# Moving the low halves of four input-projection weight blocks from VectorE to GpSimd, with the queues of ScalarE and VectorE reordered around them

## The chip, the cores and the metric

The kernel runs on one core of a Trainium2 chip. The metric is the device time of one execution in microseconds (us), the median of several runs. Engines are named as the profile names them: PE is TensorE's matrix unit, PEld its weight load, DVE is VectorE, ACT is ScalarE, POOL is GpSimd, and SP is SyncE, which only issues transfers here. Each engine works through its own instruction list in order, and engines meet only through semaphores, so a waiting instruction holds up everything behind it on its engine.

## The reference, cut to what matters

Two layers (DEPTH = 2) over 1024 tokens of width 1024. In each layer one projection feeds three kinds of mixers; their outputs are normalised by head, projected back and added to x, and a SwiGLU block follows.

```python
h = rms_norm(x, norm_mix_g[l])
proj = h @ w_in[l]                                   # 1024 -> 2304
q, k, v, z_b, x_c = jnp.split(proj, splits, axis=-1)
mix_a = neighbourhood_attention(q, k, v, rpb[l])      # 8 heads of 64
mix_b = spatial_gating(z_b, ...)                      # gelu, layer norm, 128x128 mixing
mix_c = fourier_mix(x_c)                              # real part of a 2-D DFT
mix = head_rms_norm(concat([mix_a, mix_b, mix_c]), head_norm_g[l])
x = x + mix @ w_out[l]
h = rms_norm(x, norm_ffn_g[l])
x = x + (silu(h @ w_gate[l]) * (h @ w_up[l])) @ w_down[l]
```

## The kernel before, in words

**High and low halves.** Matmuls run on a rounded 32-bit format (fp32r). For accuracy every operand is held as a rounded high half, made by ACT as a copy (`w_hi`, `in_n_hi`, ...), and a low half, made by a subtraction raw minus high (`w_lo`, `in_n_lo`, ...). `split3` (lines 2181 to 2185) issues three matmuls for each product of tiles: high by high, low by high, high by low. The low half overwrites the raw values in place, so nobody may still need the raw values then.

**The input projection.** It is done as fourteen block products in the order of `IN_PRODUCTS` (line 61), numbered n = 0 to 13 here. Each has four PSUM banks (j = 0 to 3) and four contraction steps (k = 0 to 3), and two weight pieces of 128x1024 (i = 0, 1), the second needed from k = 2 on. The products are a seven-product scheme for 2x2 blocks: some operands are sums or differences of input blocks (`in_n` is made by `differences` from three blocks of x, `later_differences` makes others from it), and some weight pieces are sums of up to three blocks. Those are loaded by SP and then completed by POOL, whose transfers add to what lies in SBUF (`add_term`, line 798). n = 4 and n = 5 take two such additions. The finished sums of n = 4 and n = 5 are also stored to HBM (`store_sum`, line 558) for the last two products; the low half of those pieces waits for that store (`s2_stored`).

**Who empties a bank.** A product that shares banks with an earlier one waits until that one has been taken out (`tap`): n = 0, 1 by ACT, n = 2, 3 by DVE, n = 4 to 9 mostly by ACT. Product n = 4 waits bank by bank for DVE's `tap(3, j)`. After n = 1, PE runs the Fourier mixer's position transform, five parts a = 0 to 4 for each of two halves f. In the second half, part a = 2 reuses a bank and waits for ACT's first copy into `dft_t` (line 1080), and ACT makes that copy only after all sixteen `norm` operations of DVE (`x_normed`), since the two share memory. Then come banks 0 and 1 of n = 2, the channel transform, banks 2 and 3, n = 3, and so on.

**Before the change**, DVE makes all low halves of the input weights (`block_lo`, line 1537), POOL makes none of them: there it computes the powers for the norms (`pow`, lines 813, 815, 822, 828, 832), and issues the additions. In the output projection POOL makes the low halves (`piece_lo`, line 787), so both ways are in the profile.

**Start of attention.** Attention runs over 64 pairs of tile and head, two at a time. `scores(i)` on PE waits until `logits` of DVE has taken out the pair before (`l_made`). Interleaved are the turning of the probabilities (`turn_probs`), `values`, and eight `turn_batch` that turn the outputs of the other two mixers; the batches of the gating mixer wait for `head_scale(1, MB)` on DVE, which needs a reduction on DVE (`head_norm`) and then a power on POOL (line 832). The query halves of the second row block, `q_hi` on ACT and `query_rest(0, c)` on DVE, are needed from `scores(4)` on.

Order of everything is written out by hand; there is no scheduler.

## Time and profile before

| | before |
|---|---|
| median of 3 runs | 2042.94 us (2042.37 to 2043.64) |
| the profiled execution, its own time | 2042.94 us |
| its span (first to last instruction) | 2041.1 us |
| PE busy | 2011.0 us (99%) |
| DVE busy | 1538.0 us (75%) |
| ACT busy | 902.7 us (44%) |
| POOL busy | 208.8 us (10%) |
| mean granted clock of PE | 0.993 |

The span is 1.8 us less than the execution's time; that part lies before and after the instructions. Times in the rows are counted from the span's start. Layer 0 runs its input projection at 36 to 208 us, and layer 1 does the same some 1006.9 us later. A row of the timeline gives start, duration, engine, line, operation and tiles, the count if several of one kind were merged, and in brackets how long the engine had been idle and what ended that. Instructions on DVE and ACT overlap a little, so four in a merged row tell the pace better than the duration of one.

### The profile page before, as it was taken

The numbers are of one execution on the slowest core, as the hardware profiler recorded it, in microseconds if no ns is written. First come the engines' busy times: TensorE is split into PE (matmuls) and PEld (weight loads), VectorE is DVE, ScalarE is ACT, GpSimd is POOL, SyncE is SP. The second block draws the span as 40 slices with busy tenths as digits, with TensorE's granted clock in tenths as the row PEclk, the third lists the DMA queues.
The fourth block names the chain that finished last, engine by engine and source line by source line (L and its number), as shares of the span: only waits on it lengthen the run. The fifth ranks groups of instructions, "written<-read, shape, count | busy, mean of one in ns | idle before, by whom it ended". The sixth has DMA issues, their size and how long they took to land.

```text
span 2041.1 us, 28134 instructions
## 1 busy us (share of the span) xinstructions
PE 2011.0 (99%) x10156; PEld 1672.7 (82%) x10156; DVE 1538.0 (75%) x2519; ACT 902.7 (44%) x1611; POOL 208.8 (10%) x146
## 2 busy tenths in 40 slices
PE   7999999999999999999999999999999999999998
PEld 7888788888888888888898877888888888888887
DVE  7846864799878778787877488647997877878877
ACT  6453773443333333444644547634433333334443
POOL 1221233200000000000013121531000000000000
PEclk9999899999999999999999998999999999999999
DMA  7965744125333337633478667331253333383333
GB/s 238 215 165 154 225 149 145 47 88 174 126 107 109 99 103 263 193 95 97 119 207 202 154 179 228 135 129 42 104 171 128 109 102 100 109 324 104 96 95 124
DMA packets 131560, 293.70 MB, mean 144 GB/s; under 512 B 13024, under 2 KB 18016, under 8 KB 131168
## 3 DMA queue, kind: packets, MB, share of 16 engines
q1 hardware_dynamic: 105760, 242.63, 36.5%
q0 software_dynamic: 10880, 20.97, 6.1%
q10 hardware_dynamic: 14784, 28.31, 3.8%
q8 instruction: 82, 1.34, 0.3%
q14 instruction: 54, 0.44, 0.1%
HBM read 232.62 MB, written 59.24 MB: 143 GB/s over the span
## 4 chain that ended last, share of the span: by engine, by line
PE 90%; DVE 6%; ACT 2%; issue 2%; ACTq 0%; POOL 0%; DMA 0%; DVEq 0%
PE bank L2183 27%; PE bank L2185 27%; PE bank L2184 27%; PE bank L2385 2%; PE bank L2404 2%; PE bank L2334 2%; DVE s_lo L1429 1%; DVE t_lo L1847 0%; PE bank L2297 0%; ACT h_hi L880 0%; PE bank L2426 0%; PE bank L2313 0%; PE bank L2419 0%; ACT s_hi L953 0%; DVE h_lo L1754 0%
## 5 line engine op out<-in xcount | busy, mean ns | idle before, releaser
L2183 PE MATMUL bank<-t_hi,s_hi 128*128 128x512 f32 (+1 forms) x1336 | 517.7, 387 | 0.7 <-DVE hid_cu L1960 0.4
L2184 PE MATMUL bank<-t_lo,s_hi 128*128 128x512 f32 (+1 forms) x1336 | 517.1, 387 | 0.0
L2185 PE MATMUL bank<-t_hi,s_lo 128*128 128x512 f32 (+1 forms) x1336 | 517.1, 387 | 0.0
L2183 PEld LDWEIGHTS bank<-t_hi,s_hi 128*128 128x128 f32 x1336 | 251.1, 188 | 52.2 <-DVE hid_cu L1960 1.3
L2185 PEld LDWEIGHTS bank<-t_hi,s_lo 128*128 128x128 f32 x1336 | 251.1, 188 | 50.8
L2184 PEld LDWEIGHTS bank<-t_lo,s_hi 128*128 128x128 f32 x1336 | 251.1, 188 | 50.5
L2183 PE MATMUL bank<-b_hi,s_hi 128*128 128x512 f32 x528 | 206.3, 391 | 0.1
L2185 PE MATMUL bank<-b_hi,s_lo 128*128 128x512 f32 x528 | 205.8, 390 | 0.0
L2184 PE MATMUL bank<-b_lo,s_hi 128*128 128x512 f32 x528 | 205.7, 390 | 0.0
L953 ACT ACTIVATE s_hi<-w_u 128x512 fp32r<-128x512 f32 x142 | 89.6, 631 | 232.8 <-PE bank L2185 175.6
L953 ACT ACTIVATE s_hi<-w_down 128x512 fp32r<-128x512 f32 x154 | 97.3, 632 | 200.2 <-PE bank L2185 199.5
L1429 DVE TENSOR_TENSOR s_lo<-w_down,s_hi 128x512 fp32r<-128x512 f32 x154 | 107.6, 698 | 75.2 <-ACT s_hi L953 75.1
L953 ACT ACTIVATE s_hi<-w_g 128x512 fp32r<-128x512 f32 x142 | 89.4, 630 | 163.7 <-PE bank L2185 104.8
L791 POOL TENSOR_TENSOR w_lo<-w_raw,w_hi 128x1024 fp32r<-128x1024 f32 x34 | 84.3, 2494 | 689.2 <-ACT w_hi L893 577.4
L893 ACT ACTIVATE w_hi<-w_raw 128x1024 fp32r<-128x1024 f32 x91 | 93.0, 1053 | 64.0 <-DMA w_raw<-in_win 46.8
L2183 PEld LDWEIGHTS bank<-b_hi,s_hi 128*128 128x128 f32 x528 | 99.2, 188 | 21.2 <-issue 0.9
L2185 PEld LDWEIGHTS bank<-b_hi,s_lo 128*128 128x128 f32 x528 | 99.2, 188 | 20.7
L2184 PEld LDWEIGHTS bank<-b_lo,s_hi 128*128 128x128 f32 x528 | 99.2, 188 | 20.2
L1439 DVE TENSOR_TENSOR t_lo<-t_raw,t_hi 128x512 fp32r<-128x512 f32 x154 | 105.5, 685 | 8.2 <-ACT t_hi L959 8.2
L1429 DVE TENSOR_TENSOR s_lo<-w_g,s_hi 128x512 fp32r<-128x512 f32 x142 | 97.4, 686 | 10.6 <-ACT s_hi L953 10.6
L2183 PE MATMUL bank<-h_hi,w_hi 128*128 128x512 f32 x256 | 101.2, 395 | 0.0
L959 ACT ACTIVATE t_hi<-t_raw 128x512 fp32r<-128x512 f32 x154 | 94.9, 616 | 11.4 <-DMA t_raw<-hidden_b 10.0
(291 smaller groups left out, 3761.7 us busy)
## 6 DMA issues: line engine op xcount, KB each, us to landing
w_raw<-in_win SPq DMA_DIRECT2D x50, 512.0 KB, 5.5
w_g<-in_wg SPq DMA_DIRECT2D x44, 512.0 KB, 3.5
w_u<-in_wu SPq DMA_DIRECT2D x44, 512.0 KB, 4.4
t_raw<-hidden_t SPq DMA_DIRECT2D x88, 256.0 KB, 2.6
w_raw<-in_win POOLq DMA_DIRECT2D x40, 512.0 KB, 7.1
bias<-in_bias SPq DMA_DIRECT2D x24, 768.0 KB, 5.3
t_raw<-hidden_b SPq DMA_DIRECT2D x66, 256.0 KB, 2.6
hidden_b<-hid_g SPq DMA_DIRECT2D x60, 256.0 KB, 2.0
```

The source lines that it names most:

```text
L791: nc.gpsimd.tensor_tensor(WL[s][:, :], WR[s][:, :], WH[s][:, :], ALU.subtract).then_inc(w_ready, 1)
L893: nc.scalar.activation(WH[s][:, :], WR[s][:, :], ACT.Copy).then_inc(w_hi, 1)
L953: nc.scalar.activation(SH[q % W_RING][:, :], weight_block(q), ACT.Copy).then_inc(s_hi, 1)
L959: nc.scalar.activation(TH[t][:, :], TR[t][:, :], ACT.Copy).then_inc(t_hi, 1)
L1429: nc.vector.tensor_tensor(SL[q % W_RING][:, :], weight_block(q), SH[q % W_RING][:, :], ALU.subtract)\
L1439: nc.vector.tensor_tensor(TL[t][:, :], TR[t][:, :], TH[t][:, :], ALU.subtract).then_inc(t_lo, 1)
L2183: nc.tensor.matmul(bank, lh, rh, start=start, stop=False, skip_group_check=reopened)
L2184: nc.tensor.matmul(bank, lh, rl, start=False, stop=False, skip_group_check=reopened)
L2185: return nc.tensor.matmul(bank, ll, rh, start=False, stop=stop, skip_group_check=reopened)
L2334: mm = nc.tensor.matmul(score_bank(i, e).rearrange("p (r c) -> p r c", c=KC), qs[hp, c, q0:q0 + P], grid(ks[hp, c, :])[:, 4 * rr:4 * rr + ...
L2385: mm = nc.tensor.transpose(B[2 + t % 2][:, n * P:(n + 1) * P], L[:, t % 4, n * P:(n + 1) * P], IDENT[:, :])
L2404: mm = nc.tensor.matmul(B[VALUE_BANK][e * DH:(e + 1) * DH, c * P:(c + 1) * P], VB[j % 2][:, rr + n, h * DH:(h + 1) * DH], PT[:, h % 4, n * ...
```

## The change: what it does

- On POOL: the low halves of n = 2, 3, 4 and 5 (eight pieces a layer) are made there, placed between the additions: both of n = 2 first, then the first addition for n = 4, one piece of n = 3, the second addition for n = 4, the other piece, the first addition for n = 5, both pieces of n = 4, the second addition for n = 5, the addition for n = 6, both pieces of n = 5. The waits for `s2_stored` move with them.
- On DVE: those four `block_lo` are gone. The low halves of `b11` come ahead of the eight `norm`; `differences(0)` comes ahead of the `dft_t` copies; `differences(1..3)`, the low halves of `n2` and `tap(2)` are interleaved; `later_differences` all come ahead of `tap(3)`.
- On ACT: the high half of piece (3, 1) moves up between two banks of `tap(1)`; the high halves of `n2` and of n = 4 move behind the copies of the Fourier mixer's result.
- At the start of attention: `head_norm(1, MB)` comes ahead of `logits(0)`; `head_scale(1, MB)` comes right behind `tap(13, 3)`; the query halves come right behind the first two probabilities (ACT) and ahead of `logits(2)` (DVE).
- On SP: one wait ahead of `store_sum(l, 5)` is gone.

```diff
@@ SP
                 load_blocks(l, 6, 2)
-                sp.wait_ge(w_ready, split_nth(l, piece(4, 1)))
                 store_sum(l, 5)
@@ POOL
+            def blocks_lo(l, *products):
+                for n in products:
+                    for i in range(2):
+                        if n in IN_THIRDS:
+                            pool.wait_ge(s2_stored, 64 * l + 32 * (IN_THIRDS.index(n) + 1))
+                        piece_lo(l, piece(n, i))
...
+                pool.wait_ge(w_ready, split_nth(l, piece(1, 1)))
+                blocks_lo(l, 2)
                 add_term(l, 4, 1)
+                piece_lo(l, piece(3, 0))
                 add_term(l, 4, 2)
+                piece_lo(l, piece(3, 1))
                 add_term(l, 5, 1)
+                blocks_lo(l, 4)
                 add_term(l, 5, 2)
                 add_term(l, 6, 1)
+                blocks_lo(l, 5)
                 pool.wait_ge(hs_var, l * 2 + 1)
@@ ACT
                 tap(0)
-                tap(1)
+                tap(1, 0, 1)
+                piece_hi(l, piece(3, 1))
+                tap(1, 2, 3)
 
                 act.wait_ge(x_normed, l * 16 + 16)
...
-                piece_hi(l, piece(3, 1))
-                blocks_hi(l, 4)
-                operand("n2")
                 act.wait_ge(dft_full, l * 8 + 8)
...
+                operand("n2")
+                blocks_hi(l, 4)
                 act.wait_ge(mc_made, l * 4 + 4)
...
                 probs(0)
                 probs(1)
+                for c in range(4):
+                    wait_tapped(act, l, 13, c)
+                    nc.scalar.activation(q_view(QH, 2 * c), q_view(QR_, 2 * c), ACT.Copy).then_inc(qk_hi, 1)
...
-                    if i == 1:
-                        for c in range(4):
-                            wait_tapped(act, l, 13, c)
-                            nc.scalar.activation(q_view(QH, 2 * c), q_view(QR_, 2 * c), ACT.Copy).then_inc(qk_hi, 1)
@@ DVE
-                        dve.wait_ge(w_ready, split_nth(l, 1))
-                        if n in IN_THIRDS:
-                            dve.wait_ge(s2_stored, 64 * l + 32 * (IN_THIRDS.index(n) + 1))
+                        dve.wait_ge(w_ready, split_nth(l, piece(5, 1) if n > 5 else 1))
...
+                for k in range(4):
+                    operand_low("b11", k)
 
                 for h in range(2):
                     for k in range(4):
                         norm(4 * h + k, 0)
-                for k in range(4):
-                    operand_low("b11", k)
-                block_lo(2)
+                differences(0)
                 for b in range(3):
                     ...
+                for k in range(1, 4):
+                    differences(k)
+                    operand_low("n2", k - 1)
+                    tap(2, k - 1)
+                operand_low("n2", 3)
+                tap(2, 3)
                 for k in range(4):
-                    differences(k)
-                block_lo(3)
-                for k in range(4):
-                    operand_low("n2", k)
-                block_lo(4)
-                tap(2)
-                tap(3, 0, 1)
-                later_differences(0)
-                later_differences(1)
-                tap(3, 2)
-                later_differences(2)
-                later_differences(3)
-                tap(3, 3)
-                block_lo(5)
+                    later_differences(k)
+                tap(3)
...
                 tap(13, 2)
+                head_norm(1, MB, SQB[0][:, :, :])
...
                 logits(0)
                 logits(1)
                 tap(13, 3)
-                head_norm(1, MB, SQB[0][:, :, :])
+                head_scale(1, MB)
...
+                    else:
+                        for c in range(4):
+                            query_rest(0, c)
...
-                    if i == 2:
-                        for c in range(4):
-                            query_rest(0, c)
-                        head_scale(1, MB)
```

## Rows read from the trace of the kernel before

**Rows 1.** Page, part 1: busy time by engine.
```profile
PE 2011.0 (99%) x10156; PEld 1672.7 (82%) x10156; DVE 1538.0 (75%) x2519; ACT 902.7 (44%) x1611; POOL 208.8 (10%) x146
```
**Rows 2.** Windows of 10 us, core 0: PE, PEld, DVE, ACT, POOL, PEclk, DMA share, GB/s.
```profile
100.00:110.00 10.00, 10.00 (x46) 8.29 (x45) 6.49 (x8) 5.37 (x9) 5.82 (x1) 1.00 0.33 100
```
**Rows 3.** Windows of 1 us, same columns, start of attention.
```profile
218.00:219.00 1.00, 1.00 (x12) 0.68 (x8) 1.00 (x3) 1.00 (x3) 0.00 (x0) 0.56 0.00 0
...
228.00:229.00 1.00, 1.00 (x9) 0.54 (x7) 0.05 (x1) 1.00 (x3) 0.00 (x0) 0.82 1.15 225
```
**Rows 4.** Timeline of PE: transform part a = 2, first matmuls of n = 4, n = 5.
```profile
66.30 0.60 PE L2297 MATMUL bank<-twiddle,dft 128*128 128x256 f32 x2
...
94.75 0.39 PE L2183 MATMUL bank<-w_hi,in_n_hi 128*128 128x512 f32 x1
...
105.63 0.39 PE L2183 MATMUL bank<-in_n_hi,w_hi 128*128 128x512 f32 x1
```
**Rows 5.** Timeline of DVE between the transforms.
```profile
52.05 1.42 DVE L1588 SCALAR_TENSOR_TENSOR dft<-dft_sums,dft_even_odd 128x256 f32<-128x256 f32 x4
53.39 5.38 DVE L1483 SCALAR_TENSOR_TENSOR x_res<-x_res,g_mix,rstd_low 128x512 f32<-128x512 f32 x8
58.69 2.49 DVE L1491 TENSOR_TENSOR in_b_lo<-x_res,in_b_hi 128x512 fp32r<-128x512 f32 x4
```
**Rows 6.** Timeline of ACT in the same stretch.
```profile
50.70 2.95 ACT L893 ACTIVATE w_hi<-w_raw 128x1024 fp32r<-128x1024 f32 x3
...
63.10 0.60 ACT L1080 ACTIVATE dft_t<-bank 128x512 f32<-128x512 f32 x1 [0.76 <-PE bank L2299]
...
72.15 0.63 ACT L917 ACTIVATE in_n_hi<-in_n 128x512 fp32r<-128x512 f32 x1 [0.78 <-DVE in_n L1501]
...
80.18 0.72 ACT L1100 ACTIVATE xc_tok<-bank 128x384 f32<-128x384 f32 x2
```
**Rows 7.** Timelines of POOL and DVE where their work overlaps, output projection.
```profile
325.84 4.75 POOL L791 TENSOR_TENSOR w_lo<-w_raw,w_hi 128x1024 fp32r<-128x1024 f32 x2 [5.15 <-ACT w_hi L893]
374.35 5.38 POOL L791 TENSOR_TENSOR w_lo<-w_raw,w_hi 128x1024 fp32r<-128x1024 f32 x2 [6.15 <-ACT w_hi L893]
...
374.56 0.74 DVE L1839 SCALAR_TENSOR_TENSOR t_lo_raw<-x_res,g_ffn,bank 128x512 f32<-128x512 f32 x1
375.22 5.05 DVE L1847 TENSOR_TENSOR b_lo<-t_lo_raw,b_hi 128x512 fp32r<-128x512 f32 x2
```
**Rows 8.** Timeline of POOL: the first two additions issued.
```profile
48.17 2.63 POOL L807 DMA_DIRECT2D w_raw<-in_win  x2 [2.27 <-DMA w_raw<-in_win]
```
**Rows 9.** Transfers: issues, KB each, median us to landing (whole kernel).
```profile
w_raw<-in_win SPq DMA_DIRECT2D x50, 512.0 KB, 5.5
...
w_raw<-in_win POOLq DMA_DIRECT2D x40, 512.0 KB, 7.1
...
w_sum_qk<-w_raw SPq DMA_DIRECT2D x4, 512.0 KB, 6.9
```
**Rows 10.** Timelines of ACT, DVE, POOL and PE at the start of attention.
```profile
202.85 1.92 ACT L1142 ACTIVATE mix_sq<-uv_tok 128x2048 f32<-128x2048 f32 x1 [13.79 <-DVE uv_tok L1702]
...
208.90 2.27 DVE L1625 TENSOR_REDUCE head_ss<-mix_sq 128x32 f32<-128x2048 f32 x1
...
...
218.77 2.31 DVE L1633 TENSOR_TENSOR uv_tok<-uv_tok,head_rstd 128x2048 f32<-128x2048 f32 x1
...
211.55 5.45 POOL L832 TENSOR_TENSOR head_rstd<-head_ss,minus_half 128x32 f32<-128x32 f32 x1 [31.80 <-DVE head_ss L1628]
...
212.48 0.45 PE L2334 MATMUL bank<-k_hi,q_hi 64*128 64x384 f32 x2 [1.45 <-DVE minus_max L1717]
...
223.16 0.69 PE L2334 MATMUL bank<-k_hi,q_hi 64*128 64x384 f32 x2 [0.90 <-DVE minus_max L1717]
...
228.22 0.50 PE L2334 MATMUL bank<-k_hi,q_hi 64*128 64x384 f32 x2
...
231.05 0.45 PE L2334 MATMUL bank<-k_hi,q_hi 64*128 64x384 f32 x2
```

## The prediction

> **What bounds the kernel now.** I read the page's busy times first: PE is busy for 99% of the span, DVE for 75%, POOL for 10% [rows 1]. Then windows of 10 us through the input projection: PE shows 10.00 of 10.00, DVE leaves a third free [rows 2]. So in the projection there is nothing to win by relieving DVE; the change can only keep PE busy there, or stall it. Then the start of attention, where PE does wait: before `scores(2)` it is idle 1.45 us for DVE [rows 10], and for some 10.2 us it runs at 1.2 GHz, between a window of granted clock 0.56 and one of 0.82 [rows 3]. That is the only stretch that the change could shorten.
>
> I follow layer 0; layer 1 has the same order. "Needed at" is the time at which PE takes a thing up before the change.
>
> **A row that decides.** Two low halves on POOL alone take 4.75 us, 2.38 us each. Where DVE subtracts two SBUF tensors at the same time, two of DVE's take 5.05 us and POOL's two take 5.38 us [rows 7]. At DVE's pace without POOL (four in 2.49 us, [rows 5]) these two would take 1.3 us. So they don't share: each waits for the other's instruction to end, in turn. A DVE operation with one operand in PSUM, issued while the same POOL instruction ran, took 0.74 us and was not held up [rows 7]. The Trainium skill's page SBUF — State Buffer, section Who interferes with whom, says that a DVE instruction with two SBUF inputs and a GpSimd instruction that reads SBUF exclude each other for the whole instruction; the trace agrees (5.05 us for two). It speaks against this change: the eight pieces a layer go to POOL, and most of what DVE does meanwhile has two SBUF inputs.
>
> **Step 1, the pieces of n = 2 and 3.** `w_hi` of n = 2 is there from 51.75 us [rows 6]. POOL's first piece starts behind a running DVE operation at 52.1 and ends at 54.5; one of DVE's four last transform sums follows (0.34 us each by [rows 5]); the second piece runs 54.85 to 57.2; then the other sums, to 58.3 instead of 53.4. PE needs them at 61.6, so that is hidden. POOL issues two additions in 2.63 us [rows 8], now at 57.2 instead of 48.2. The first piece of n = 3 runs 60.2 to 62.6 and holds up one of the four low halves of `b11` (0.6 us each), which end at 63.2. The eight `norm` follow at 0.66 us each [rows 5], to 68.5. With 7.1 us to landing [rows 9] the additions land at 64.4 and 65.6, POOL issues the next, and its second piece of n = 3 comes up at about 67: it takes 2.4 us ahead of the last `norm`, whose end is then 70.9. ACT's first `dft_t` copy waits for that last `norm` and takes 0.60 us [rows 6]; PE needs it at 66.3 [rows 4]. Before, `norm` was through at 58.7 [rows 5] and this wait had 4 us of cover. Now PE stands until 69.25 without, 71.65 with the last collision: 2.95 or 5.35 us. I take 4.2, as the landing time decides between the two. ACT waits for the load of piece (3, 1) ahead of this too, issued at 58.3 with 5.5 us to landing [rows 9]: 64 plus 1 us, not the last one.
>
> **Step 2, n2 and the pieces of n = 4.** From here on times are before step 1's shift. ACT now makes the high halves of `n2` behind the Fourier copies, which end at 80.9 [rows 6]. DVE stands for the first (to 81.55), then does four low halves, four `tap(2)` (0.6 each) and two pairs of `differences` (1.4 a pair: ACT's wait of 0.78 plus 0.63 between two pairs, [rows 6]) to 89.15, and eight `later_differences` (4.8) to 93.95; `tap(3, 0)` ends at 94.6. PE needs it at 94.75 [rows 4]: just hidden, if nothing else comes. But ACT gets to `w_hi` of n = 4 at 87.5 to 89.5, and POOL's two pieces run 88.65 to 91.0 and 91.6 to 94.0, each ahead of one `later_differences`. Those end at 98.2 and `tap(3, 0)` at 98.9. PE stands for 4.35 us (3.8 if POOL runs both pieces without one of DVE's in between). The pieces themselves, at 94.0, are not late.
>
> **Step 3, the pieces of n = 5.** `add_term(5, 2)` now stands behind the pieces of n = 4: issued at 94.0 and 95.2 instead of 75 to 79. It has to land, be stored (both stores: `s2_stored`), and only then may POOL write the low half. Landing 6 to 7.1 us [rows 9], so the second at 102; store 3.5 to 8 us around its median of 6.9 [rows 9], taken as 6.5: 108.5. POOL's pieces: 110.9 and 113.3. PE needs the first at 105.6 [rows 4], with step 2's delay 109.9, and the second 1.4 us later: 1.1 and 1.0 us of waiting, 2.1 together; with an early store 0, with a late one 4.1. What follows hides: POOL's power (5.45 us, [rows 10]) from 113.3, `head_scale` 2.2, `block_lo(6)` 1.2 give 122.2, needed at 122.8.
> The page DMA: Bandwidth & Descriptors, section on the anatomy of a DMA on the gpsimd path, gives 2.0 us plus bytes by 436 GB/s, an estimate of 3.2 us for 512 KB; the trace shows 7.1 us [rows 9]. By the page's figure step 3 would cost nothing.
>
> **The clock.** Three stalls of 2 to 5 us a layer, in a stretch that was always busy. The trace shows that PE's clock fell to 1.2 GHz after short waits with work between, and stayed for 10.2 us [rows 3]. At half the rate each us of full work costs half a us more. If it falls, a case costs up to 5.1 us (10.2 by half), if not, 0. I take 1.8 us for step 1 and the same for step 2, less what step 3 would have waited anyway: 3.0 a layer in place of 3.6, and step 3 counted as 1.5 in place of 2.1.
>
> **Step 4, start of attention.** ACT's squares end at 204.8 [rows 10]. The reduction (2.27) now runs in a gap of DVE from 205.24 and ends with its scaling at 207.7. POOL's power takes 5.45 us [rows 10], so `head_rstd` is there at 213.35. DVE has `logits(0)`, `logits(1)`, `tap(13, 3)` to do until 209.3, and then stands at `head_scale` for 4.0 us. Behind it are 2.2 us of scaling [rows 10], four `query_rest` at 0.6 us, two `logits` at 0.5: `scores(2)` can start at 219.05 instead of 212.48 [rows 10]. PE is idle for 8 us there. In exchange the later pairs lose 4.7 us of DVE work and the reduction: at full clock `scores(3)`, `scores(4)` and `scores(5)` come at 222.4, 225.2 and 228.0, against 228.22 before [rows 10]: nothing lost. A step takes 5.06 us at the low clock (223.16 to 228.22) and 2.83 at the high one (228.22 to 231.05) [rows 10]. After 8 us of idleness PE surely starts low; two slow steps cost 4.5 us. I take 1.5 us (0 to 4.5): PE works without gaps from 219.05 on, which it didn't before, so the clock should return sooner.
>
> SP's removed wait costs and brings nothing: the additions land later than it.
>
> **Sum.** A layer: 4.2 + 4.35 + 1.5 + 3.0 + 1.5 = 14.55; I round the two layers to 28.5 us. The profiled execution takes 2042.94 us, 1.8 more than its span, and the median is the same 2042.94. Forecast: 2071.5 us. Bounds of its own: 2 x (2.95 + 3.8 + 0 + 0 + 0) = 13.5, so 2056.4; and 2 x (5.35 + 4.4 + 4.1 + 5.0 + 4.5) = 46.7, so 2089.6.
>
> **Rivals.**
> - *The collisions don't count.* POOL and DVE interleave without loss in these shapes. For it: nothing but the size of the sample in [rows 7]. Then the transform sums and `norm` are on time (step 1 is 0), `tap(3, 0)` comes at 94.6 (step 2 is 0.1), and step 3, without step 2's delay, waits 5.3 us (stored at 107.5, plus 2.4, against 105.6, plus 1.0). With 1.2 for the clock and 0.7 for attention: 2 x 7.3 = 14.6 us, 2057.5.
> - *Transfers land early.* With additions and stores near 3.5 to 4 us, step 3 vanishes and step 1 goes its cheaper way: 2 x (2.95 + 4.35 + 0 + 1.8 + 0.7) = 19.6, 2062.5. For it: the queues are emptier around 95 us than before; against it the 7.1 and 6.9 us of the medians. The page's figure above belongs here.
> - *Clock bound.* All three stalls and attention each run the low clock long: 2 x (5.35 + 4.4 + 2.1 + 5.0 + 4.5) = 42.7, 2085.6.
> - *Faster.* The reduction in DVE's gap and the earlier query halves do their work: `head_rstd` is back before DVE has done `tap(13, 3)`, PE's 1.45 us and the waits behind it go, and the 10.2 us at the low clock too. Price: up to 2 x (1.45 + 2.5) = 7.9 us less, 2035, if the projection stays covered. It decides at 209.3 us: POOL's power would have to end before that, and with 5.45 us it ends at 213.35.
> - *Nothing.* Everything in the projection stays hidden and attention's shift evens out: 2043. `norm` would have to end before 65.6 and `tap(3, 0)` before 94.75.
>
> **Chances.** Forecast 0.45, no collisions 0.17, early transfers 0.17, clock bound 0.12, faster 0.05, nothing 0.04. The range for 8 in 10 reaches from just under the rival without collisions to the clock-bound one: 2053 to 2087. Faster or slower by under 0.2% (4 us), which is about what a measurement of this kernel can tell from no change, is "same": 0.04; faster 0.05; slower 0.91.
>
> **What would show it.** DVE's operations with two SBUF inputs between 52 and 70 and between 88 and 98 us last up to 3 us instead of 0.7, next to POOL's `w_lo` of 2.4 us. PE waits for ACT's `dft_t` in the second transform, for DVE's `v_tok` at the first matmul of n = 4, for POOL's `w_lo` at n = 5, and for DVE's `minus_max` for 8 us at `scores(2)`, behind a `head_scale` that waited for POOL. The granted clock drops near those stalls. Wrong would be: DVE at its old durations beside POOL, no wait at n = 4, or a POOL power that takes less than 2 us. The weakest terms are the clock and where exactly an addition lands, since a few tenths decide whether one more piece gets ahead of the last `norm`.

## The result and the profile after

| | before | after |
|---|---|---|
| median | 2042.84 us (2042.37 to 2043.64, 4 runs) | 2076.57 us (2074.49 to 2078.06, 4 runs) |
| ratio | 1 | 1.0164, 95% interval 1.0146 to 1.0181 |
| profiled execution, its span | 2042.94, 2041.1 us | 2076.69, 2074.7 us |
| mean granted clock | 0.993 | 0.990 |

The change costs 33.7 us. The forecast was 2071.5 us in a range of 2053 to 2087. All medians and ratios here and below are of fast runs; one of the four runs of e2 was slow (3249 us at a mean granted clock of 0.58) and is left out.

Page of the changed kernel, busy time (part 1), and the group of POOL's low halves (part 5: total, mean in ns, then idle time before):

```profile
PE 2017.0 (97%) x10156; PEld 1673.1 (81%) x10156; DVE 1549.4 (75%) x2503; ACT 901.9 (43%) x1611; POOL 249.6 (12%) x162
...
L790 POOL TENSOR_TENSOR w_lo<-w_raw,w_hi 128x1024 fp32r<-128x1024 f32 x50 | 128.9, 2591 | 765.7 <-ACT w_hi L905 631.2
```

Sixteen subtractions went over to POOL (50 in place of 34), and yet DVE is busy for 11 us more than in [rows 1]: what holds it up counts as busy. A share of busy time can't show such a hold; a duration of one instruction can.

Waits of PE in the changed kernel (total, times, longest):

```profile
PE bank L2338 <- DVE minus_max L1722: 16.1, 2, 8.1
PE bank L2187 <- DVE h_lo L1339: 11.0, 1, 11.0
PE bank L2187 <- DVE v_tok L1538: 7.5, 2, 3.8
PE bank L2301 <- ACT dft_t L1094: 6.6, 2, 3.3
PE bank L2187 <- POOL w_lo L790: 3.4, 4, 1.0
PE bank L2301 <- DVE dft L1598: 1.6, 2, 0.9
...
PE bank L2187 <- ACT q_raw L1062: 0.9, 1, 0.9
```

The row of `h_lo` is the start of the kernel and was there before (10.2 us). The others are the places that the prediction names, one that it had called hidden, the transform sums (`dft`), and one that it doesn't name (ACT's tap into `q_raw`).

Timeline of PE in the changed kernel, the same instructions as in [rows 4, 10], first layer:

```profile
63.91 1.13 PE L2301 MATMUL bank<-twiddle,dft 128*128 128x256 f32 x4 [0.89 <-DVE dft L1598]
...
107.66 0.47 PE L2187 MATMUL bank<-w_hi,in_n_hi 128*128 128x512 f32 x1 [3.77 <-DVE v_tok L1538]
...
237.27 0.69 PE L2338 MATMUL bank<-k_hi,q_hi 64*128 64x384 f32 x2 [8.05 <-DVE minus_max L1722]
...
247.81 0.45 PE L2338 MATMUL bank<-k_hi,q_hi 64*128 64x384 f32 x2
```

Taking the same instruction in both traces at seven places of each layer, and at the start, shows where the time was lost (us; "step" is what a place adds to the one before it):

| first matmul of | before, after | step | before, after | step |
|---|---|---|---|---|
| | layer 0 | | layer 1 | |
| xc turned (start) | 46.95, 48.26 | 1.31 | | |
| position transform | 61.55, 63.91 | 1.05 | 1068.48, 1088.88 | 0.81 |
| its part a = 2 | 66.30, 72.25 | 3.59 | 1073.23, 1097.22 | 3.59 |
| channel transform | 73.91, 82.89 | 3.03 | 1080.84, 1104.96 | 0.13 |
| n = 4 | 94.75, 107.66 | 3.93 | 1101.68, 1129.74 | 3.94 |
| n = 5 | 105.63, 121.45 | 2.91 | 1112.56, 1143.47 | 2.85 |
| scores(1) | 208.99, 227.17 | 2.36 | 1215.92, 1248.41 | 1.58 |
| scores(5) | 228.22, 247.81 | 1.41 | 1235.13, 1268.73 | 1.11 |

The steps add to 19.6 us in the first layer (1.3 of them the start, which differs between executions) and 14.0 in the second, together the 33.6 us between the spans.

Two steps are the clock's. Windows of the changed kernel, columns as in [rows 3]: behind the wait for `dft_t` in layer 0 and in layer 1, and behind n = 4 in layer 0.

```profile
72.00:78.00 6.00, 5.75 (x14) 4.53 (x15) 5.34 (x6) 0.96 (x3) 4.12 (x3) 0.50 1.10 254
...
109.00:112.00 3.00, 3.00 (x9) 2.31 (x8) 2.68 (x3) 1.47 (x2) 0.00 (x0) 0.50 1.12 204
...
1098.00:1104.00 6.00, 6.00 (x28) 5.03 (x27) 4.81 (x7) 0.00 (x0) 3.12 (x3) 1.00 1.10 242
```

In the first layer PE works at 1.2 GHz there (14 matmul instructions in 6 us); in the second, behind the same wait of 3.3 us, at 2.4 GHz (28 in 6 us). That is the 3.03 against 0.13 us of the table.

**Step 1 in the changed kernel.** DVE, POOL and ACT, timelines of the first layer, beside [rows 5, 6, 8]:

```profile
53.36 10.50 DVE L1598 SCALAR_TENSOR_TENSOR dft<-dft_sums,dft_even_odd 128x256 f32<-128x256 f32 x4
63.78 2.48 DVE L1503 TENSOR_TENSOR in_b_lo<-x_res,in_b_hi 128x512 fp32r<-128x512 f32 x4
66.19 5.38 DVE L1495 SCALAR_TENSOR_TENSOR x_res<-x_res,g_mix,rstd_low 128x512 f32<-128x512 f32 x8
...
53.19 5.06 POOL L790 TENSOR_TENSOR w_lo<-w_raw,w_hi 128x1024 fp32r<-128x1024 f32 x2 [5.99 <-ACT w_hi L905]
58.20 2.60 POOL L806 DMA_DIRECT2D w_raw<-in_win  x2
59.89 3.34 POOL L790 TENSOR_TENSOR w_lo<-w_raw,w_hi 128x1024 fp32r<-128x1024 f32 x1
...
69.89 3.89 POOL L790 TENSOR_TENSOR w_lo<-w_raw,w_hi 128x1024 fp32r<-128x1024 f32 x1 [1.53 <-ACT w_hi L905]
...
71.60 1.36 ACT L1094 ACTIVATE dft_t<-bank 128x512 f32<-128x512 f32 x3 [0.83 <-DVE x_res L1495]
```

Four sums take 10.50 us, where they took 1.42. Taken one by one in the trace, the first ends when POOL's first subtraction ends, the second when its second does, and the third runs from 58.46 to 63.5: through both DMA issues and through POOL's third subtraction. Then the low halves of `b11` and the eight `norm` run at their old pace (2.48 and 5.38 us) although POOL's fourth subtraction begins at 69.89, between the last of them: here POOL waits 1.5 us (3.89 for one of 2.4). The last `norm` ends at 71.6, and `dft_t` follows.

**Steps 2 and 3.** DVE and POOL, timelines of the first layer:

```profile
98.03 2.47 DVE L1520 SCALAR_TENSOR_TENSOR x_res<-in_n,x_res 128x512 f32<-128x512 f32 x1
100.42 2.88 DVE L1522 SCALAR_TENSOR_TENSOR x_res<-in_n,x_res 128x512 f32<-128x512 f32 x1
103.22 0.68 DVE L1520 SCALAR_TENSOR_TENSOR x_res<-in_n,x_res 128x512 f32<-128x512 f32 x1
...
97.54 5.21 POOL L790 TENSOR_TENSOR w_lo<-w_raw,w_hi 128x1024 fp32r<-128x1024 f32 x2 [20.52 <-ACT w_hi L905]
102.69 4.92 POOL L806 DMA_DIRECT2D w_raw<-in_win  x4
119.03 4.73 POOL L790 TENSOR_TENSOR w_lo<-w_raw,w_hi 128x1024 fp32r<-128x1024 f32 x2 [11.42 <-DMA w_sum_qk<-w_raw]
```

Two later differences, one behind each of POOL's low halves of n = 4, take 2.47 and 2.88 us in place of 0.6. Until 119.03 POOL waits for a store (11.42 us) before it may write the low half of n = 5.

**Step 4.** POOL and DVE, timelines at the start of attention, beside [rows 10]:

```profile
226.07 5.45 POOL L844 TENSOR_TENSOR head_rstd<-head_ss,minus_half 128x32 f32<-128x32 f32 x1 [28.13 <-DVE head_ss L1632]
...
231.56 2.29 DVE L1637 TENSOR_TENSOR uv_tok<-uv_tok,head_rstd 128x2048 f32<-128x2048 f32 x1 [3.98 <-POOL head_rstd L844]
233.77 2.49 DVE L1669 TENSOR_TENSOR q_lo<-q_raw,q_hi 128x512 fp32r<-128x512 f32 x4
```

DVE stands 3.98 us for POOL's power; the prediction had 4.0.

### The profile page after: what moved, and what is told of

Read it like the earlier page. It is cut to its first block, busy times and chain, and to the rows that moved or that the text cites. A ratio compares the mean times of both kernels' runs of the same rounds, so it can differ in the third digit from the quotient of the medians.

```text
span 2074.7 us, 28126 instructions
## 1 busy us (share of the span) xinstructions
PE 2017.0 (97%) x10156; PEld 1673.1 (81%) x10156; DVE 1549.4 (75%) x2503; ACT 901.9 (43%) x1611; POOL 249.6 (12%) x162
## 4 chain that ended last, share of the span: by engine, by line
PE 83%; DVE 7%; issue 4%; POOL 2%; ACT 2%; DMA 1%; ACTq 0%; DVEq 0%; POOLq 0%
PE bank L2187 25%; PE bank L2189 25%; PE bank L2188 25%; PE bank L2389 2%; PE bank L2408 2%; PE bank L2338 2%; DMA w_raw<-in_win 1%; DVE x_res L1495 1%; POOL w_lo L790 1%; DVE s_lo L1441 1%; POOL head_rstd L844 1%; DVE t_lo L1851 0%; PE bank L2430 0%; PE bank L2317 0%; DVE in_b_lo L1503 0%
## 5 line engine op out<-in xcount | busy, mean ns | idle before, releaser
L790 POOL TENSOR_TENSOR w_lo<-w_raw,w_hi 128x1024 fp32r<-128x1024 f32 x50 | 128.9, 2591 | 765.7 <-ACT w_hi L905 631.2
```

The costliest lines, as they stand in the source:

```text
L790: nc.gpsimd.tensor_tensor(WL[s][:, :], WR[s][:, :], WH[s][:, :], ALU.subtract).then_inc(w_ready, 1)
```

## The experiments

All ratios are against runs of the kernel before on the same chip, with 95% intervals; the changed kernel's is 1.0164. A difference of two ratios is turned into us by 2043. A range here is that of single runs.

**The attention part undone (e1).**

```
 DVE   tap(13, 2)
-      head_norm(1, MB, ...)
       logits(0); logits(1); tap(13, 3)
-      head_scale(1, MB)
+      head_norm(1, MB, ...)
...
       if i == 2:
+          query_rest(0, 0..3)
+          head_scale(1, MB)
```

The low halves of the query leave `i == 0`, and ACT's high halves go back from behind `probs(1)` to `i == 1`.

> The changed kernel with its last part undone: the reduction of the second head norm, its scaling and the query's high and low halves stand at their old places again. Scores(2) then comes 8 us earlier, scores(5) 1.4 us earlier, as the markers of the two traces differ by 1.41 us there. My theory (the part costs 1.4 us a layer): 2073.8 us, and no wait of 8 us at scores(2). Rival (the part is worth nothing by itself, the 1.4 us belong to the clock that the earlier stalls left behind): 2076.6 us.

Measured: 2071.5 us (2069.3 to 2074.3), 1.0143 (1.0129 to 1.0157), so 4.3 us less; the wait of 8 us is gone, those of [rows 10] are back. The two intervals reach some 3 us to either side of each ratio and overlap, so the time alone allows anything from nothing to 8 us, my 2.8 included; what is shown is that the wait is gone. The profiled execution was e1's fastest. It had no low clock behind `dft_t` in the first layer, but had it in the second (columns as in [rows 3]):

```profile
70.00:78.00 8.00, 7.53 (x34) 6.33 (x35) 6.06 (x7) 1.19 (x3) 4.35 (x3) 1.00 1.11 243
...
1094.00:1096.00 2.00, 2.00 (x7) 1.54 (x6) 2.00 (x4) 0.00 (x0) 1.67 (x2) 0.50 1.11 261
```

The changed kernel's execution has it the other way round: 0.50 for 6 us in the first layer, none in the second. So from the wait for `dft_t` to the channel transform it saved only 1.2 us, both layers together. It ran at full clock at another place, in the attention of the second layer: the step from scores(4) to scores(5) takes 2.8 us there, where the kernel before takes 5.1 at the low clock in both layers. From scores(1) to scores(5), e1 takes 1.4 us less than the changed kernel in the first layer and 3.4 in the second. So a part of the 4.3 us may be the clock, which isn't the same in each execution; e9 below measures the attention part in a kernel that has no stall in the projection.

**Low halves of n = 2, 3 back on DVE (e2), and of n = 4, 5 (e3).**

```
 e2, POOL
-      blocks_lo(l, 2)
-      piece_lo(l, piece(3, 0)); piece_lo(l, piece(3, 1))
+      pool.wait_ge(w_ready, split_nth(l, piece(3, 1)))
       blocks_lo(l, 4)
 e2, DVE
       norm x8
+      block_lo(2)
       differences(0); dft copies
+      block_lo(3)
...
 e3, SP
+      sp.wait_ge(w_ready, split_nth(l, piece(4, 1)))
       store_sum(l, 5)
 e3, POOL
-      blocks_lo(l, 4); blocks_lo(l, 5)
 e3, DVE
       tap(2, 3)
+      block_lo(4)
       later_differences x4; tap(3)
+      block_lo(5)
```

> The changed kernel with the low halves of n = 2 and 3 on DVE again (behind the norms and behind the Fourier copies, before differences(1)); those of n = 4 and 5 stay on POOL. My theory (collisions with POOL make the transform sums and the norms late): PE's waits for the dft sums and for dft_t go, 4.2 us in the first layer with 3.0 us of low clock behind them, 4.0 us in the second, so 11 us less: 2065.5 us, the eight norms end near 61 us, and n = 4 is late still by 3 to 4 us. Rival (the queue orders, not the collisions, make them late): the waits stay, 2076 us.

Measured: 2064.28 us (2064.2 to 2065.8, three runs), 1.0109 (1.0093 to 1.0124), 11.2 us less by the ratios; 11 was expected. No wait for `dft` or `dft_t` is left, that for `v_tok` stays (3.8 us twice), as does that for `w_lo` at n = 5. The cause of step 1 is POOL's four subtractions.

> The changed kernel with the low halves of n = 4 and 5 on DVE again (n = 4 ahead of the later differences, n = 5 behind the taps of n = 3), and SP's old wait with them; n = 2 and 3 stay on POOL. My theory: the waits for w_lo at n = 5 go (1.7 us a layer), and that at n = 4 shrinks from 3.8 to about 1.5 us, since two subtractions of 0.65 us now stand ahead of the later differences in place of two holds of 2.4 us; with 1.9 us of low clock that is 10 us less, 2066.5 us. Rival (what makes v_tok late is the order of DVE's queue, with all later differences ahead of the taps): n = 4 stays 3.8 us late, and only the waits at n = 5 go, 2073 us.

Measured: 2062.42 us (2062.2 to 2063.5), 1.0099 (1.0084 to 1.0115), 13.3 us less. Waits of PE, e3:

```profile
PE bank L2304 <- ACT dft_t L1093: 6.6, 2, 3.3
PE bank L2190 <- DVE v_tok L1537: 4.1, 2, 2.1
```

The wait at n = 4 shrinks from 3.8 to 2.1 us (1.5 was expected), and there is none for `w_lo`. With the 1.7 us a layer at n = 5 that makes 6.8 us of waits, 0.9 of a late tap and 3.7 of low clock behind n = 4, which this profile doesn't have: 11.4 of the 13.3 us. The mechanism held, the size was 3 us too small.

**New orders alone: no low half on POOL (e4).**

```
 POOL
-      blocks_lo(l, 2)
-      piece_lo(l, piece(3, 0)); piece_lo(l, piece(3, 1))
-      blocks_lo(l, 4); blocks_lo(l, 5)
 DVE
+      block_lo(2); block_lo(3); block_lo(4); block_lo(5)
```

They stand on DVE where e2 and e3 have them, and SP's old wait is back as in e3.

> The changed kernel with no low half on POOL: only the new orders of DVE's and ACT's queues are left, the attention part included. My theory (collisions and POOL's queue cost most of it): n = 4 waits 1.5 us a layer, attention costs 1.4 us, the clock a little over 1 us, 8 us over the kernel before: 2050.5 us. Rival (the orders cost most): more than 2065 us.

Measured: 2051.31 us (2049.5 to 2052.2), 1.0041 (1.0028 to 1.0054). PE waits 2.1 us at n = 4 and 8.1 us at scores(2), and nowhere else in these stretches. Of 33.7 us, the orders alone explain 8.4.

**Who held the third transform sum (e5).**

```
 POOL  add_term(l, 4, 1)
+      pool.wait_ge(fft_step, (l + 1) * FFT_STEPS)
       piece_lo(l, piece(3, 0))
```

> The changed kernel with one wait more: POOL takes up the first piece of n = 3, which stands right behind its two DMA issues, only when all transform sums are done. It tells who held the third sum from 58.46 to 63.5 us. My theory (the DMA issues do not hold DVE, the subtraction queued behind them does, already before it starts): sums three and four take 0.34 us each from 58.5 on, PE's wait for the dft sums goes (0.9 and 0.7 us), the norms end 2 us earlier, about 69.5, and the wait for dft_t shrinks from 3.3 to about 2 us: 2 x 2.1 us less, 2072.3 us. Rival (the DMA issues hold DVE themselves): the third sum ends at 60.9 still, the first piece of n = 3 then meets the low halves of b11 just as before, the norms end at 71.6, and the time stays within 1 us of 2076.6.

Measured: 2073.86 us (2072.2 to 2075.7), 1.0157 (1.0143 to 1.0170): 1.4 us less by the ratios, 2.7 by the medians. The intervals overlap, and the rival's 2076.6 within 1 us isn't clearly excluded by the time; the rows decide. DVE and POOL, timelines of e5:

```profile
51.88 5.84 DVE L1599 SCALAR_TENSOR_TENSOR dft<-dft_sums,dft_even_odd 128x256 f32<-128x256 f32 x4
57.64 5.86 DVE L1504 TENSOR_TENSOR in_b_lo<-x_res,in_b_hi 128x512 fp32r<-128x512 f32 x4
63.43 5.38 DVE L1496 SCALAR_TENSOR_TENSOR x_res<-x_res,g_mix,rstd_low 128x512 f32<-128x512 f32 x8
...
56.72 2.61 POOL L806 DMA_DIRECT2D w_raw<-in_win  x2
58.41 3.34 POOL L790 TENSOR_TENSOR w_lo<-w_raw,w_hi 128x1024 fp32r<-128x1024 f32 x1
```

The four sums take 5.84 in place of 10.50 us: the third and fourth now pass while POOL issues its DMAs (56.72 to 59.3). So the issues don't hold DVE. What does is the subtraction behind them, and before its own row begins: in the changed kernel the third sum was held from 58.46, 1.4 us ahead of the subtraction's start at 59.89. The size was again less than expected, and the rows say why: the hold didn't go, it passed to the next in line. One low half of `b11` now lasts some 4 us (four in 5.86 in place of 2.48), and the norms end 1.3 us earlier, not 2 (17.1 us behind the start of POOL's first subtraction, 68.81 against 51.72, in place of 18.4, 71.57 against 53.19). The wait for `dft` is gone, that for `dft_t` is 3.2.

**Taps of n = 3 ahead of the later differences (e6), and the second addition of n = 5 ahead of the low halves of n = 4 as well (e7).**

```
 e6 and e7, DVE
-      later_differences(0..3); tap(3)
+      tap(3, 0, 1); later_differences(0); later_differences(1)
+      tap(3, 2); later_differences(2); later_differences(3); tap(3, 3)
 e7, POOL
-      blocks_lo(l, 4); add_term(l, 5, 2)
+      add_term(l, 5, 2); blocks_lo(l, 4)
-      pool.wait_ge(s2_stored, 64 * l + 32 * (IN_THIRDS.index(n) + 1))
+      pool.wait_ge(s2_stored, 64 * (l + 1))
```

> The changed kernel with the first taps of n = 3 ahead of the later differences on DVE, as in the kernel before. PE's wait for v_tok at n = 4 (3.8 us) goes in both theories. Mine (the low half of n = 5 is late by itself, it hangs on the second addition, its store and POOL, none of which waits for n = 4): the low half is ready at the same 121.4 us, PE comes to it at 114.8 and waits 6.6 us there in place of 1.0, so nothing is won: 2076.6 us, within 1.5. Rival (each stall is a loss of its own): 2 x 3.8 us less and 1.9 us of low clock, 2067 us.

Measured: 2076.68 us (2074.8 to 2077.9), 1.0171 (1.0157 to 1.0185): nothing won. Waits of PE, e6:

```profile
PE bank L2191 <- POOL w_lo L790: 13.1, 2, 6.5
```

The 3.8 us at n = 4 are gone and stand at n = 5, where 1.0 and 0.7 have become 6.5. The two stalls are in series: each covers the other. The 6.5 us also hold the 1.9 us of low clock that followed n = 4 (3.8 + 1.9 + 1.0 = 6.7): when PE could start n = 5 was set by the store and POOL, not by what PE lost before it. In both layers the low clock now follows the wait at n = 5 (0.50 from 120 to 124 us in the first), and the later small waits for `w_lo` (0.7) and `q_raw` (0.9) are gone.

> As the run before it, and POOL also issues the second addition of n = 5 ahead of its low halves of n = 4 (these then wait for both stores). My theory (that addition stood behind w_hi of n = 4, which ACT makes only behind the Fourier copies): the addition is stored long before n = 5, the waits for v_tok and for w_lo both go, 2 x 5.5 us with 0.9 us of a tap behind them and 3.4 us of low clock: 2061.3 us. POOL still runs all eight low halves. Rival (POOL's low halves of n = 4, which now meet DVE's queue earlier or later, keep a wait of over 2 us at n = 4): 2067 us or more.

Measured: 2068.8 us (2066.5 to 2071.8), 1.0132 (1.0119 to 1.0146), 6.5 us less. My 2061.3 missed and the rival was right on the time: a wait of up to 3.1 us at n = 4 is left, for `w_lo` now (in the second layer 0.4 and 1.1 us, and 1.8 for a later tap). The rival's reason, the meeting with DVE's queue, isn't the one. Timeline of POOL, e7:

```profile
102.37 6.85 POOL L790 TENSOR_TENSOR w_lo<-w_raw,w_hi 128x1024 fp32r<-128x1024 f32 x2 [16.04 <-DMA w_sum_qk<-w_raw]
```

POOL's low halves of n = 4 now wait for both stores, and SP issues the second one behind n = 2 only (at 93.9); it lands at 102.3. I had left SP's queue out: `w_hi` of n = 4 was there at 98.3. The order of the addition was still worth the difference between e6 and e7, 8 us.

**POOL's low halves alone (e8).** The kernel before; DVE's calls of `block_lo(2)` to `block_lo(5)` go, and POOL's queue is that of the changed kernel.

> The kernel before with the eight low halves on POOL and nothing else of the change: the queues of DVE and ACT keep their old orders, attention too. If the parts simply add, this costs what separates the changed kernel from the one with new orders alone, 2076.6 - 2051.3 = 25 us: 2068 us. My theory (they don't add: the norms stand ahead of the low halves of b11 there, w_hi of n = 4 and the second addition of n = 5 come 15 to 20 us earlier, and the taps stand ahead of the later differences): only the transform sums stay late (0.9 us) and dft_t by 1.7 us, with a little of the clock 3.5 us a layer: 2050 us, and no wait at n = 4 or n = 5.

Measured: 2048.17 us (2047.2 to 2051.6), 1.0033 (1.0020 to 1.0045). The additive view falls: 6.7 us, not 25. Waits of PE, e8:

```profile
PE bank L2304 <- ACT dft_t L1093: 1.8, 2, 0.9
PE bank L2304 <- DVE dft L1599: 1.6, 2, 0.9
```

The sums are held for just as long (10.51 us), but the norms follow them at once instead of the low halves of `b11` (2.5 us), so `dft_t` is late by 0.9 us, not 3.3. At n = 4 there is no wait, and at n = 5 one of 0.2 us.

**The attention part alone (e9).** The diff of e1 turned round, on the kernel before.

> The kernel before with only the attention part of the change: reduction ahead of logits(0), scaling behind tap(13, 3), the query's high halves behind probs(1) and its low halves behind the scaling. My theory (the part costs 1.4 us a layer wherever it stands, and the other 2 us that its removal brought in the changed kernel were the low clock that this profile of it lacked near 71 us): 2045.6 us, with waits of 8 us at scores(2). Rival (removal and addition are the same): 5.1 us, 2047.9.

Measured: 2045.9 us (2045.1 to 2046.8), 1.0018 (1.0009 to 1.0026), 3.7 us by the ratio and 3.3 by the medians: the part costs time, with an interval clear of nothing. PE waits 8.1 us at each scores(2). My 2.8 us lie within the interval (1.8 to 5.3), the rival's 5.1 at its edge.

**Versions that keep what works (e10 to e12).**

```
 e10, DVE (kernel before)
       tap(13, 2)
+      head_norm(1, MB, SQB[0][:, :, :])
       logits(0); logits(1); tap(13, 3)
-      head_norm(1, MB, SQB[0][:, :, :])
 e11, DVE
+      if i == 1: query_rest(0, 0..3)
-      if i == 2: query_rest(0, 0..3)
 e12, POOL
+      add_term(l, 4, 1); add_term(l, 4, 2)
+      pool.wait_ge(x_normed, l * 16 + 16)
       blocks_lo(l, 2); piece_lo(l, piece(3, 0)); add_term(l, 5, 1)
       piece_lo(l, piece(3, 1)); add_term(l, 5, 2); blocks_lo(l, 4)
```

e11 is e10 with that, and ACT's high halves of the query behind `probs(1)`. e12 is e10 and e8 together, with this order on POOL.

> The kernel before with the reduction of the second head norm alone moved ahead of logits(0), into DVE's gap from 205.3 us; the scaling stays at i = 2, so that POOL's power of 5.45 us has until 216 us. DVE then has 2.4 us less between tap(13, 3) and logits(2). My theory: PE's wait of 1.45 us at scores(2) goes, the others behind it shrink, and the 10.2 us at the low clock stay: 2 x 1.5 to 2.2 us less, 2039.5 us. Rival one (with shorter waits the clock doesn't fall either, worth up to 5 us a layer): 2031. Rival two (the waits behind take up what scores(2) gains): 2043.

Measured: 2037.45 us (2035.5 to 2040.2), 0.9970 (0.9958 to 0.9981): faster than the kernel before by 6.1 us by the ratio and 5.2 by the medians, where I had expected 3 to 4.4. The wait at scores(2) is gone; from scores(0) to scores(5) the first layer takes 20.26 us in place of 22.41. The low clock stayed for a part of it only, 0.50 from 218 to 224 us; I had expected all 10.2 us to stay. The second layer of this execution won nothing (22.38 in place of 22.39 us), as PE waited 2.4 us there for a transfer (`v_band`) and 1.8 for `uv_tok`. The profiled execution was the slowest of the seven runs (2040.2 us), so where the others won the rest isn't shown.

> As e10, and the query's high halves follow probs(1) on ACT and its low halves stand at i = 1 on DVE, so that the scaling of 2.3 us stands alone at i = 2. My theory: 4.6 us of DVE work in front of the third step are split over two, PE's waits for uv_tok and for the later logits (1.7, 1.4, 0.7 us) halve: 1 us a layer less than e10, 2037.5 us. Rival (the low halves now hold up scores(3) in their turn): as e10 or up to 2 us a layer more.

Measured: 2036.26 us (2035.3 to 2036.6), 0.9966 (0.9954 to 0.9979). Against e10 that is nothing that the intervals can tell; a wait of 2.9 us for `probs_t` has come where others went.

> As e10, with all eight low halves on POOL, placed by what the runs have shown: POOL issues both additions of n = 4 first, takes up the low halves only behind the last norm, and issues the second addition of n = 5 ahead of the low halves of n = 4; DVE and ACT keep their old order. My theory (a low half on POOL costs nothing by itself, only what it meets on the way to PE does): the time of e10 within 1 us, with no wait for dft, dft_t, v_tok or w_lo in the projection. Rival (POOL's 2.4 us and its holds of DVE cost wherever they stand): 4 us or more above e10.

Measured: 2036.63 us (2035.1 to 2039.7), 0.9969 (0.9958 to 0.9981), that of e10 within 1 us, with all eight low halves of a layer on POOL. POOL and DVE, timelines of e12:

```profile
58.66 9.12 POOL L791 TENSOR_TENSOR w_lo<-w_raw,w_hi 128x1024 fp32r<-128x1024 f32 x3 [0.36 <-issue]
79.91 5.22 POOL L791 TENSOR_TENSOR w_lo<-w_raw,w_hi 128x1024 fp32r<-128x1024 f32 x2
...
51.79 1.42 DVE L1600 SCALAR_TENSOR_TENSOR dft<-dft_sums,dft_even_odd 128x256 f32<-128x256 f32 x4
53.13 5.39 DVE L1497 SCALAR_TENSOR_TENSOR x_res<-x_res,g_mix,rstd_low 128x512 f32<-128x512 f32 x8
58.43 2.49 DVE L1505 TENSOR_TENSOR in_b_lo<-x_res,in_b_hi 128x512 fp32r<-128x512 f32 x4
77.49 8.20 DVE L1505 TENSOR_TENSOR in_n_lo<-in_n,in_n_hi 128x512 fp32r<-128x512 f32 x4
```

The holds are still there (four low halves in 8.20 us at 77.49; the last of them alone 6.40, from 79.29 on, through two subtractions of POOL), but PE waits for none of it: its waits have no `dft`, `dft_t`, `v_tok` or `w_lo`.

## Why the prediction was right, and where its steps were not

**The bound.** Right: PE had nothing to gain in the projection, and but for 1.3 us at the start the 33.6 us between the spans are waits of PE, its clock behind them and its restarts, in the places between 62 and 248 us and their like in layer 1.

**The row that decides.** That a DVE operation with two SBUF inputs waits for a POOL subtraction was right for the sums and for the later differences, and between the changed kernel and e4, which has the same orders and no such subtraction, lie 25 us (they differ in SP's removed wait too, which no run took alone). The Trainium skill's page SBUF — State Buffer, section Who interferes with whom, has the two exclude each other for the whole instruction; the trace agrees where POOL came first (10.50 us for four sums of 0.34). That each waits for the other *in turn* wasn't: the norms run on in front of POOL (5.38 us for eight), and in e12 POOL's three subtractions take 9.12 us while DVE does four low halves in 2.49.

**Step 1 (4.2 us a layer; measured 4.64 and 4.40).** The sum was right and its parts were not. The step that failed is the sentence "then the other sums, to 58.3 instead of 53.4. PE needs them at 61.6, so that is hidden". They ended at 63.9, because the third was held through the two DMA issues and the subtraction behind them (e5), and PE waited 0.9 us. That third hold cost 4.7 us (5.06 for a sum of 0.34) where the prediction had one of 2.4 on a low half of `b11`. The collision that was to decide between 2.95 and 5.35, a piece ahead of the last `norm`, never came: the load of piece (3, 1) follows the last sum, so its `w_hi` began at 68.75 and not at 64, and by then the norms ran on in front of POOL. One miss of 2.3 us up and one of up to 2.4 down cancelled, and that was luck: the last `norm` was forecast for 68.5 or 70.9 and ended at 71.6, which is 70.3 without the start's 1.3. ACT was nearly as late by itself: that `w_hi` and two taps kept it until 70.8, 0.83 us before the last `norm` was done. The prediction had it free at 65.

**Step 2 (4.35; measured 3.93 and 3.94).** Right in mechanism and place: two later differences held, `tap(3, 0)` late, a wait of 3.77 us. e3 shows the share of POOL (3.8 to 2.1 us) and e6 the share of the order (all of it). What the sum didn't say is how far step 3 stood behind it: a mend of step 2 alone brings nothing (e6), though the sum prices it at 4.35 us a layer. The chain behind it (second addition of n = 5 behind the low halves of n = 4, its store, POOL) makes PE wait 6.5 us there.

**Step 3 (1.5 in the sum, 2.1 in the working; measured 1.00 + 0.70 and 1.04 + 0.68).** Right, on the 6 to 7 us of a landing; the additions' median was 7.7 us in the changed kernel. The Trainium skill's page DMA: Bandwidth & Descriptors, section on the anatomy of a DMA on the gpsimd path, would give 3.2 us by the estimate in the prediction; the trace disagrees, and so the rival *Transfers land early* fell.

**The clock (3.0 a layer; measured some 4.9 and 1.9).** Right in sum. In the projection of layer 0 it fell twice (3.0 behind `dft_t`, 1.9 behind n = 4), in layer 1 once (1.8). It isn't the same in each execution (e1 had it in the other layer), so this term could not be had better than as an expectation, and that its sum came out near is in part luck. Nor is it a term of its own: behind n = 4 it was covered by the late n = 5, and in e6, without the wait at n = 4, it fell behind n = 5 at the same total time.

**Step 4 (1.5; measured 1.41 and 1.11, and 3.3 us for both layers in e9).** Right by its own working: 8 us idle at scores(2), scores(5) nearly back in step.

**What was missing.** Between n = 5 and scores(1) both layers lose 2.5 us more than step 3: some 1.4 at ACT's tap into `q_raw` (0.9 us of wait in layer 0, a gap of 0.3 at the same place in layer 1), and most of the rest at restarts, as the first matmuls behind a wait stand 0.33 us apart in place of 0.23. None of it is in the sum. With 1.3 us of the start and 0.6 lost to rounding they are most of the 5.1 us that separate 2071.5 from 2076.6.

**The rivals.** *No collisions* is refuted by the 10.50 us of the sums. *Clock bound* had the right sign of the miss, not the mechanism: behind `dft_t` the clock stayed high in layer 1, and behind the waits at n = 5 in both. *Faster* named what the change could have won, and at the right place; POOL's power ended at 231.5 with DVE waiting since 227.6. e10 gets most of it (5 to 6 of the 7.9 us) by leaving the scaling where it was.

**The parts don't add.** Orders alone cost 8.4 us (e4), POOL's low halves alone 6.7 (e8), both together 33.7. The orders took away the cover on which a held DVE relied: norms behind four low halves, `n2` and `w_hi` of n = 4 behind the Fourier copies, taps behind the differences. Only the last of the three was taken apart by itself (e6 and e7); for the first there is the wait for `dft_t` with and without it (3.3 us, and 0.9 in e8).

## What to carry to other kernels

A unit that shares something with the busy one doesn't relieve it: price the moved work by how long the other's instruction is held (here 2.4 us for one of 0.34, and up to 4.7), and put it where the held instructions have cover (e12: free; the changed kernel: 25 us). Where two stalls stand in series on one engine, undo them together, since one alone is taken up by the next. To start a slow side chain early is right, to make the queue wait for its end early is not: e10 and the attention part (e9) both start the reduction early and differ in where the scaling waits for POOL, and e10 is 8.5 us the faster by the medians. They differ in the query halves too, but e11 moves those up as well, scaling left in place, and is no slower than e10.

## What the hardware showed that was not expected

- A subtraction of POOL that stands right behind DMA issues in its queue held DVE 1.4 us before its own row began (58.46 against 59.89; the same in layer 1, 1083.55 against 1084.83). The same two issues with a wait between held nothing (e5), nor did four issues with none behind them (102.69; later differences at 0.68 us). The profile's spans of POOL are rough, so the 1.4 us are less sure than the hold itself, which DVE's rows show (5.06 us for a sum of 0.34).
- Which side waits is not fixed. A run of DVE operations back to back let POOL wait (1.5 us at 69.89; three subtractions in 9.12 us in e12), but between two of POOL's subtractions queued back to back at most one of DVE's got in (in e12, at 79.29, none). Why the one run is broken into and the other isn't stays open; no run took it apart.
- The same wait of 3.3 us of PE was followed by 6 us at 1.2 GHz in one layer of an execution and by none in the other (windows above). In e1 the layers had changed places: full clock in the first, 0.50 in the second. Single runs of one kernel lie 2 to 5 us apart, and among those of the kernel before the short ones show the higher mean clock (2039.76 us at 0.998, 2044.55 at 0.995), which fits the clock as the cause of the spread but doesn't show it.
